# A decoder layer with a mixture of experts: tiny matmuls interleaved with transposes, one weight load held back, places ahead of gates, bias products moved, last load in quarters

**Profile.** The page is one execution under the profiler, slowest core; times in us unless marked ns, Lnnn a source line. Parts: engine busy times, 40 slices in busy tenths (PEclk is TensorE's granted clock), DMA queues, the critical chain, the costliest instruction groups (busy, mean ns, idle before and its releaser), DMA issues.

```text
span 1354.1 us, 18851 instructions
## 1 busy us (share of the span) xinstructions
PE 1279.0 (94%) x7746; PEld 643.5 (48%) x7746; DVE 401.7 (30%) x971; ACT 167.8 (12%) x394; POOL 14.5 (1%) x16
## 2 busy tenths in 40 slices
PE   6999999899999999999999899999989999999897
PEld 3558888778865344333433334343333434434332
DVE  4334577412343222222312212231221222222212
ACT  0003344332101000000000000000000000000000
POOL 0200000000000000000000000000000000000000
PEclk9999999999998999999999899999989999999999
DMA  9541113211668899999999999999999999999996
GB/s 367 206 180 63 63 63 113 76 65 65 264 275 351 350 427 427 427 427 428 427 427 428 427 428 427 427 428 427 428 427 428 427 427 427 429 426 428 427 426 294
DMA packets 33639, 456.24 MB, mean 337 GB/s; under 512 B 4126, under 2 KB 4510, under 8 KB 6206
## 3 DMA queue, kind: packets, MB, share of 16 engines
q1 hardware_dynamic: 33598, 455.64, 80.6%
HBM read 454.58 MB, written 1.05 MB: 336 GB/s over the span
## 4 chain that ended last, share of the span: by engine, by line
PE 74%; DMA 23%; DVE 1%; issue 1%; SPq 0%; ACT 0%; POOL 0%; DVEq 0%; POOLq 0%
PE banks L1388 71%; DMA arena<-experts 22%; PE banks L1391 4%; DVE arena L1089 1%; DMA arena<-x 0%; SPq L515 0%; DVE arena L670 0%; DVE arena L651 0%; ACT arena L1188 0%; DVE arena L664 0%; POOL arena L613 0%; DVE arena L1160 0%; DVE arena L1168 0%; ACT arena L1364 0%; SPq L506 0%
## 5 line engine op out<-in xcount | busy, mean ns | idle before, releaser
L1388 PE MATMUL banks<-arena 128*64 128x512 f32 (+9 forms) x7210 | 1214.0, 442 | 59.0 <-DMA arena<-experts 39.6
L1388 PEld LDWEIGHTS banks<-arena 128*64 128x64 f32 (+5 forms) x7210 | 585.2, 154 | 623.0 <-issue 593.6
L1160 DVE COPY arena<-banks 128x512 f32<-128x512 f32 x32 | 22.1, 692 | 367.7 <-PE banks L1388 367.7
L1126 DVE TENSOR_TENSOR arena<-banks,arena 128x512 f32<-128x512 f32 x64 | 44.1, 689 | 209.8 <-PE banks L1391 209.8
L1391 PEld LDWEIGHTS banks<-arena 128*128 128x128 f32 (+2 forms) x536 | 60.1, 140 | 82.5 <-issue 80.4
L1366 ACT ACTIVATE arena<-arena 128x256 f32<-128x256 f32 x64 | 26.6, 416 | 572.4 <-DVE arena L1130 572.4
L1391 PE MATMUL banks<-arena 128*128 128x128 f32 (+2 forms) x536 | 85.8, 285 | 11.8 <-DVE arena L664 11.1
L1364 ACT COPY arena<-banks 128x512 f32<-128x512 f32 x64 | 37.5, 586 | 267.8 <-PE banks L1388 267.8
L1089 DVE TENSOR_TENSOR arena<-banks,arena 128x512 f32<-128x512 f32 x32 | 22.1, 692 | 97.5 <-PE banks L1388 97.5
L1134 DVE SCALAR_TENSOR_TENSOR arena<-arena 128x256 f32<-128x256 f32 x64 | 27.3, 426 | 17.9 <-ACT arena L1366 17.9
L1137 DVE SCALAR_TENSOR_TENSOR arena<-arena 128x256 f32<-128x256 f32 x64 | 27.3, 427 | 2.2
(11 more groups left out here) (168 smaller groups left out, 248.5 us busy)
## 6 DMA issues: line engine op xcount, KB each, us to landing
arena<-experts SPq DMA_DIRECT2D x192, 2048.0 KB, 24.4
arena<-weights SPq DMA_DIRECT2D x22, 2048.0 KB, 8.1
arena<-x SPq DMA_DIRECT2D x2, 512.0 KB, 4.5
arena<-mem SPq DMA_DIRECT2D x1, 1024.0 KB, 13.9
arena<-x SPq DMA_DIRECT2D x1, 1024.0 KB, 17.4
out<-arena SPq DMA_DIRECT2D x2, 512.0 KB, 2.9
arena<-const SPq DMA_DIRECT2D x1, 942.5 KB, 11.8
arena<-up SPq DMA_DIRECT2D x2, 256.0 KB, 17.2
```

The costliest lines, as they stand in the source:

```text
L1126: eng.tensor_tensor(hb.rearrange("p (g c n) -> p g c n", g=2, c=4), psum[:, 6, :].rearrange("p (c g n) -> p g c n", g=2, c=4), bc(bias, 3, ...
L1160: eng.tensor_copy(osb, psum[:, 7, :]).then_inc(s["bank7_out"], 1)
L1388: return pe.matmul(o, lhsT, rhs, start=start, stop=stop, skip_group_check=True)
```

**Starting point.**

| what | value |
|---|---|
| time, median of 3 runs | 1355.44 us (1355.29 to 1357.98) |
| time of the profiled execution, and its span | 1356.35 us, 1354.1 us |
| TensorE (PE) busy | 1279.0 us, 94% of the span |
| VectorE (DVE), ScalarE (ACT), GpSimd (POOL) busy | 401.7, 167.8, 14.5 us |
| moved from HBM | 454.58 MB, of which 192 expert units of 2048 KB |
| the chain that ended last, by engine | PE 74%, DMA 23%, DVE 1%, issue 1% |

**Reference program.**

```python
def reference(...):
    h = rmsnorm(x, g_mix[l])
    q_nsa, kv_nsa, gate_nsa, p_rwkv, q_mem, merge_logits = _split(h @ w_in[l], IN_SPLITS)
    o_a, o_b, o_m = nsa_mixer(...), rwkv7_mixer(p_rwkv, ...), memory_mixer(...)
    branches = jnp.einsum('nbsc,ncd->bsnd', jnp.stack([o_a, o_b, o_m], axis=0), w_branch[l])
    gates = jax.nn.sigmoid(merge_logits + b_merge[l]).reshape(B, S, N_BRANCHES, D)
    x = x + jnp.sum(gates * branches, axis=2) @ w_out[l]
    x = x + moe_ffn(rmsnorm(x, g_ffn[l]), ...)

# rwkv7_mixer: the recurrence
    def step(state, inp):
        r_t, w_t, k_t, v_t, a_t, b_t = inp
        sa = jnp.einsum('bhvk,bhk->bhv', state, a_t)
        state = (state * w_t[:, :, None, :] + sa[..., None] * b_t[:, :, None, :]
                 + v_t[..., None] * k_t[:, :, None, :])
        return state, jnp.einsum('bhvk,bhk->bhv', state, r_t)

# moe_ffn
    logits = (t @ router_w + router_b)
    top_v, top_i = lax.top_k(logits, 4)
    gate = jnp.sum(jax.nn.one_hot(top_i, 32) * jax.nn.softmax(top_v)[..., None], axis=1)
    for e in range(32):
        hid = t @ w1[e] + b1[e]
        x_glu, x_lin = jnp.minimum(hid[:, ::2], 7), jnp.clip(hid[:, 1::2], -7, 7)
        act = x_glu * jax.nn.sigmoid(1.702 * x_glu) * (x_lin + 1.0)
        out = out + gate[:, e:e + 1] * (act @ w2[e] + b2[e])
```

**Change tried.** Five parts. (1) The core's first products A1, A, KR and Rb are ordered with transposes between them, all behind the last of the four inputs; the transposes of the attention outputs and of `a` go around M1; banks are given by hand; four of the merge steps that filled between M1 and the levels go behind UW and rhat. (2) The load of the weights "merge5" waits also for the UW product of the second half. (3) In the router, the keeping of x in PSUM (`x1_kept(1)`) comes ahead of the ranks, and VectorE makes the places Pk before it normalises the gates. (4) The products with the second biases go from the first expert's stage to the third's. (5) The last expert's last unit comes in four loads of a quarter each, each with its own semaphore.

```diff
@@ -179,6 +179,17 @@
     return jobs
 
 
+CORE_BANKS = {("A1", 0): 6, ("A1", 1): 7, ("vtok", 0): 1, ("vtok", 1): 2, ("A", 0): 0, ("A", 1): 5,
+              ("tok", "k", 0): 3, ("tok", "k", 1): 4, ("KR", 0, 0): 6, ("KR", 1, 0): 7, ("KR", 0, 1): 1, ("KR", 1, 1): 2,
+              ("tok", "b", 0): 0, ("tok", "b", 1): 5, ("Rb", 0): 3, ("Rb", 1): 4, ("oaT", 0): 6, ("oaT", 1): 7,
+              ("M1", 0): 0, ("M1", 1): 1, ("omT", 0): 2, ("omT", 1): 5, ("ta", 0): 3, ("ta", 1): 4}
+
+
+def core_jobs():
+
+    return list(CORE_BANKS)
+
+
 JOBS = ([("hT", q, t) for t in range(TT) for q in range(2)] + [("q", t) for t in range(TT)]
         + [("mT", q, t) for t in range(TT) for q in range(2)] + [("kc", t) for t in range(TT)]
         + [(w, t) for w in ("vg", "qm") for t in range(TT)] + [("kcT",)]
@@ -187,12 +198,7 @@
         + [("qkT", t, q) for t in range(TT) for q in range(3)]
         + [("memT", w, t) for w in "qk" for t in range(TT)] + [("cT",)]
         + attention_jobs()
-        + [("vtok", t) for t in range(TT)]
-        + [("tok", "k", t) for t in range(TT)] + [("ta", hh) for hh in range(2)] + [("tok", "b", t) for t in range(TT)]
-        + [(w, hh) for w in ("A1", "A") for hh in range(2)] + [("KR", hh, t) for hh in range(2) for t in range(TT)]
-        + [("Rb", hh) for hh in range(2)]
-        + [("oaT", t) for t in range(TT)] + [("omT", t) for t in range(TT)]
-        + [("M1", e) for e in range(2)] + merge_jobs("levels") + [("KV", e) for e in range(2)] + inverse_jobs()
+        + core_jobs() + merge_jobs("levels") + [("KV", e) for e in range(2)] + inverse_jobs()
         + [("UW", c, t) for t in range(TT) for c in range(2)] + [("rhat", e) for e in range(2)]
         + [("Q", e) for e in range(2)] + [("PT", c) for c in (1, 2)]
...
@@ -516,6 +523,8 @@
                              ).then_inc(expert_in[j][k], 16)
 
             for n, name in enumerate(W1_UNITS[:-2]):
+                if name == "merge5":
+                    filled(sp, ("UW", 1, 1))
                 if n == W1_AT["branch1"]:
                     filled(sp, ("Y", 1))
                     for half in range(2):
@@ -597,8 +606,12 @@
                     with sp.Fori(1, NE // 2) as i:
                         for k in range(2):
                             reload_expert(k, r * NE + i * 2 + k, i * 2 + k, i * 2 + (k - 1))
-            for j in (W2_AT, W2_AT + 1):
-                reload(1, rounds * NE - 1, NE - 1, j)
+            reload(1, rounds * NE - 1, NE - 1, W2_AT)
+            sp.wait_ge(s["o_full"], rounds * NE)
+            for c in range(4):
+                sp.dma_start(unit_slots[W2_AT + 1][1][:, c * D:(c + 1) * D],
+                             ins["experts"][NE - 1, W2_AT + 1][:, c * D:(c + 1) * D]
+                             ).then_inc(expert_in[W2_AT + 1][1] if c == 3 else s[f"last{c}_in"], 16)
             for t in range(TT):
                 sp.wait_ge(s["y_left"], t + 1)
                 sp.wait_ge(s["y_right"], t + 1)
@@ -1064,10 +1077,6 @@
                 settle()
                 do(eng.tensor_tensor_reduce(gat[:, t], ex[:, t], sel[:, t], 1.0, 0.0, ALU.mult, ALU.add,
                                             es[:, t:t + 1]))
-            settle()
-            do(eng.reciprocal(er, es))
-            settle()
-            do(tt(gat, gat, bc(er, 2, NE), ALU.mult), s["gat_done"])
 
             full(("rank",))
             rank = B(("rank",))[:, 0:TT * NE].rearrange("p (t e) -> p t e", t=TT)
                     do(ins_, s["P_ready"]) if (k, t) == (1, TT - 1) else do(ins_)
+            settle()
+            do(eng.reciprocal(er, es))
+            settle()
+            do(tt(gat, gat, bc(er, 2, NE), ALU.mult), s["gat_done"])
+
+            settle()
             for r in range(ROUNDS):
                 if r:
@@ -1289,18 +1304,20 @@
                 full(job)
                 free(cp(dst, B(job).rearrange("p (a n) -> p a n", n=dst.shape[-1])), job)
 
-            for t in range(TT):
-                copied(tok["k"][:, t], ("tok", "k", t))
+            def channels_of_heads(w, dst):
+                for t in range(TT):
+                    full((w, t))
+                    free(cp(dst[:, :, t * P:(t + 1) * P], B((w, t)).rearrange("p (c n) -> p c n", c=4)), (w, t))
+
+            for w in "kb":
+                for t in range(TT):
+                    copied(tok[w][:, t], ("tok", w, t))
+            channels_of_heads("oaT", oaT)
+            for e in range(2):
+                copied(Mm[:, e], ("M1", e))
+            channels_of_heads("omT", omT)
             for hh in range(2):
                 copied(Ka[:, hh], ("ta", hh))
-            for t in range(TT):
-                copied(tok["b"][:, t], ("tok", "b", t))
-            for w, dst in (("oaT", oaT), ("omT", omT)):
-                for t in range(TT):
-                    full((w, t))
-                    free(cp(dst[:, :, t * P:(t + 1) * P], B((w, t)).rearrange("p (c n) -> p c n", c=4)), (w, t))
-            for e in range(2):
-                copied(Mm[:, e], ("M1", e))
             for e in range(2):
                 copied(KV[:, e], ("KV", e))
@@ -1639,12 +1656,76 @@
                 for ins_, job in zip(last, jobs):
                     fill(ins_, job)
 
+            def products(w, left, right, flip=False):
+
+                pairs((w, 0), (w, 1))
+                last = {}
+                for t in range(TT):
+                    for j in range(4):
+                        for hh, e, c in QUADS:
+                            last[hh] = mm(at(c if flip else e, (w, hh), (4 * t + j) * CH),
+                                          til[left][HALF[hh], j, chunk(t, e)], til[right][HALF[hh], j, chunk(t, e)])
+                filled_both((last[0], last[1]), ((w, 0), (w, 1)))
+
+            def key_products(t):
+
+                pairs(("KR", 0, t), ("KR", 1, t))
+                last = {}
+                for j in range(4):
+                    for hh, e, c in QUADS:
+                        last[hh] = mm(at(e, ("KR", hh, t), j * P, P).rearrange("p (w n) -> p w n", w=2),
+                                      til["k"][HALF[hh], j, chunk(t, e)],
+                                      two_of(HALF[hh], region + j * S + t * P + e * CH, til_a_at - region))
+                filled_both((last[0], last[1]), (("KR", 0, t), ("KR", 1, t)))
+
+            def head_rows(w, src):
+                for t in range(TT):
+                    use((w, t))
+                    flat = src[:, t].rearrange("p h d -> p (h d)")
+                    for c in range(4):
+                        last = turn(B((w, t))[:, c * P:(c + 1) * P], flat[:, c * P:(c + 1) * P])
+                    fill(last, (w, t))
+
+            pe.wait_ge(s["tilde_done"], 4)
+            products("A1", "a", "b")
             for t in range(TT):
                 token_major(("vtok", t), pp[:, 8:12, :], t)
-            pe.wait_ge(s["tilde_done"], 1)
+            products("A", "a", "b", True)
             for t in range(TT):
                 token_major(("tok", "k", t), til["k"], t)
-            pe.wait_ge(s["tilde_done"], 3)
+            key_products(0)
+            token_major(("tok", "b", 0), til["b"], 0)
+            key_products(1)
+            token_major(("tok", "b", 1), til["b"], 1)
+            products("Rb", "b", "r")
+
+            def heads_of(hh, j):
+                return slice(hh * DH, hh * DH + DH)
+
+            def by_chunk_half(w, product):
+
+                pairs((w, 0), (w, 1))
+                last = {}
+                for t in range(TT):
+                    for j in range(4):
+                        for hh, e, c in QUADS:
+                            last[e] = product(hh, e, c, t, j, 4 * t + j)
+                filled_both((last[0], last[1]), ((w, 0), (w, 1)))
+
+            pe.wait_ge(s["values_done"], 1)
+            head_rows("oaT", osum)
+
+            filler = [(ct, c, k) for ct in MERGES["levels"] for c in range(2) for k in range(KD)]
+
+            def fill_in(n):
+
+                for _ in range(n):
+                    ct, c, k = filler.pop(0)
+                    channel_step(("merge", ct), f"merge{ct // 4}", ct % 4, c, k)
+
+            taken(pe, ("A1", 1))
+            by_chunk_half("M1", lambda hh, e, c, t, j, b: turn_at(at(c, ("M1", e), b * CH), T1[HALF[e], hh, b, :], HALF[e]))
+            head_rows("omT", omem)
             pairs(("ta", 0), ("ta", 1))
             for t in range(TT):
...
-
-            def fill_in(n):
-
-                for _ in range(n):
-                    ct, c, k = filler.pop(0)
-                    channel_step(("merge", ct), f"merge{ct // 4}", ct % 4, c, k)
-
-            taken(pe, ("A1", 1))
-            by_chunk_half("M1", lambda hh, e, c, t, j, b: turn_at(at(c, ("M1", e), b * CH), T1[HALF[e], hh, b, :], HALF[e]))
-            fill_in(6)
+            fill_in(2)
             taken(pe, ("KR", 1, 1))
             taken(pe, ("vtok", 1))
@@ -1761,14 +1784,14 @@
                                      Mm[HALF[c], e, b, :],
```

(70 more changed lines are left out.)

**After the run.** Faster: a run takes 0.53% less time than it did.

The changed kernel takes 1348.56 us (median of 5 runs, 1346.06 to 1349.74) against 1355.29 us before (5 runs, 1352.68 to 1357.98): ratio 0.9947, 95% interval 0.9933 to 0.9960, so 6.7 us faster.

The account below looks back on a forecast made before the run. The end was taken to hang on the unbroken stream of expert weights at 427 GB/s, so on how early TensorE reaches the first experts. Core 4.5, router 0.8 and biases 0.7 sum to 6.0 us: 1349.4 us, range 1344.5 to 1353.5.

Parts of the forecast that it names:

- The stream of expert weights passes on what is gained ahead of it: Experts: from about 475 us weights move unbroken at 427 GB/s; the end is that moment plus a fixed time.
- The last load in quarters: Last expert's last unit: no visible change expected, since TensorE hardly had to wait for it.
- Core, 4.5 us forecast: Core: removing both TensorE gaps is worth 7 us; 4.5 counted, since a gap can reappear in the tiny products.
- interleaving should shrink the first gap: Core at 260 to 265 us, TensorE busy 2.74 of 5.00 us: interleaving should reduce this idle of over 2 us.
- about 2 us of idle and 1 to 1.5 us of clock: Core: each gap idles TensorE over 2 us, and the lower granted clock after it costs another 1 to 1.5 us.
- the second gap: Core at 300 to 305 us, TensorE busy 2.77 of 5.00 us: the held load should move away from it.
- the keeping of x fills an idle of 2.03 us: Router before the ranks: the idle takes in x1_kept, whose four passes at half clock take 3.4 us.
- the gates, now behind the places, open a new one: Router: gathering stands behind the gates, which VectorE finishes after the places, so a new idle of about 2 us arises.
- Router, 0.8 us forecast: Router: 0.8 us net gain from x1_kept filling the idle, against a new idle and a possibly lower clock.
- the clock would sink again: Router: the clock may sink again during gathering, after the new idle of about 2 us.
- Biases, 0.7 us forecast: First experts: moving the biases lets a down-projection's loads be issued earlier, worth about 0.7 us.
- one stretch of 2 us with a share of 0.72: First experts at 472 to 474 us: the only DMA idle there that moving the biases could recover, 0.6 us.

**Why the prediction of 1349.4 us was right, and where its steps were not.**

The forecast was 6.0 us of gain, to 1349.4 us within 1344.5 to 1353.5; measured were 1348.56 us and a gain of 6.7 us. The main cause of the gain is the wait put ahead of one 2 MB weight load. With that wait alone, two lines in the load queue, the kernel before went from 1355.27 to 1351.51 us, and with everything changed but the wait it took 1351.68 instead of 1348.56 us. The other four parts together account for the remaining 3 us (1351.51 to 1348.56), and no time resolves what any one of them is worth.

**The stream of expert weights passes on what is gained ahead of it: right.** The changed kernel's profiled execution reached the branch products 5.0 us sooner (375.30 against 380.33 us), the last expert's third unit landed 10.1 us sooner (1318.35 against 1328.48), and from there to the end it took 25.65 against 25.62 us. The last load in quarters thus brought nothing, as forecast: TensorE ran the last down-projection in one piece of 7.09 us in both.

**Core, 4.5 us forecast: the sum right, the first half's reason wrong.** TensorE's two idles over 2 us each came with a 2 MB load. The second load, held back, left TensorE busy for 5.00 of 5.00 us in the kernel before, where it had been 2.77; freed again in the changed kernel, it brought back an idle of 2.81 us and a clock at 0.82 and 0.84 behind it. Moving the first load from 254 to 264 us moved its idle of 1.54 us from 260.14 to 268.66 us. So these idles come with the loads, and the order of the products sets only their size. The step that failed is "interleaving should shrink the first gap", as a gain: it did shrink (2.51 to 1.54 us), but with the whole order undone the way from the core's first copy to the branch products was 120.61 us, against 120.76 with it, and the time 1348.35 against 1348.56 us. The levels start 2.25 us sooner in the new order, but 1.8 us of it is given back behind them, where four steps of the merge projection that had run ahead of them now stand. Over five traces with the second load held, three in the new order and two in the old, the order is worth some 0.6 us on that way (120.25 against 120.84 us on average), which no time resolves. The held load is worth 4.4 us between those milestones (125.47 to 121.06), half of it idle and half the slow clock behind it, where I had counted about 2 us of idle and 1 to 1.5 us of clock; freed again in the changed kernel, it cost 3.2 us there (120.76 to 123.95). That the core's sum of 4.5 us came out is thus partly luck: nearly all of it came from the second gap.

TensorE waits there for nothing that the profile names, and the rows point to its own instructions. Matmuls of 17 ns each (99 records in 1.73 us) use them up faster than anything else here, and the instruction queue moved 32 packets of together 0.52 MB, 16 KB each, through the same DMA engines as the load. The eight traces have 16 such idles of over 0.2 us in the core, and each ends 2.2 to 2.8 us behind one of these packets. Beside a load the packet comes late: in the kernel before none moved from 293.2 to 301.55 us, and TensorE stood from 301.61 to 303.84 us; with the load held they came at 293, 298 and 302 us, and it did not stand. The Trainium skill, "Runtime: NRT & Kernel Launch", section "Instruction fetch mechanics", says that a sequencer fetches its next block of 16 KiB through a DMA queue of its own while it runs the present one; the size of the packets agrees. It also calls this fetch mostly hidden; here, among tiny matmuls, 16 idles end behind such a packet. Six of the 16 idles, of 0.25 to 1.05 us, stood over 4 us behind any load, at a DMA share of 0.02 or less, so tiny matmuls seem to outrun their instructions by themselves too, and a load makes it worse. No run changed the fetch, and the packets do not say whose instructions they carry, so this last link rests on timing; that the second load causes the idle near 300 us is shown.

**Router, 0.8 us forecast: too small.** Two things were put against each other: the keeping of x fills an idle of 2.03 us, and the gates, now behind the places, open a new one. The new idle was 1.45 us, not 2, and the clock stayed at 1.00 through gathering, so gathering started 53.3 us after the branch products instead of 56.3: 3.0 us. With the keeping alone put back, the idle of 2.03 us, the clock of 0.50 and a start at 56.2 us were back, so the gain hangs on the keeping's place; VectorE's new order without it is worth 0.1 us. The wrong step is that the clock would sink again, though it can: in two of the five profiled executions with this router it did, to 0.50 while gathering, which cost 1.6 us each. And only the trace shows the 3 us: with the keeping put back the time was 1348.49 us, unchanged within an interval of about 2.5 us.

**Biases, 0.7 us forecast: half of what it was.** They take TensorE about 3.8 us, but the gain is bounded by how long the DMA engines run dry for want of the next issue. I read one stretch of 2 us with a share of 0.72; the stretch ahead of it, with a share of 0.95, belonged to it, and the rate is the better measure (262 GB/s in each of the two, where 430 is full, 1.6 us together). With the biases put back the stretches fell to 295 and 229 GB/s, and the stream's end came 1.4 us later than in an execution with the same clock while gathering. The time moved by 1.2 us, which the intervals do not resolve.

**The sum.** By the traces it is 4.7 us in the core, 5.1 us behind it (3.7 go with the keeping and 1.4 with the biases) and 0.3 us upstream, 10.1 us in all; the medians say 6.7. The bytes agree with the 5.1 us: against 428 GB/s the DMA engines lost 4.7 us of moving between 50 and 70 us after the first branch product before, and 1.3 us in the changed kernel (4.65 with the keeping put back); in the 40 us behind that they lost 1.7 us before and 0.1 us after (1.7 with the biases put back). The profiled pair was a lucky one: 1356.35 us against a median of 1355.29, and 1346.06, the fastest of five, against 1348.56. Single executions do differ that much: the first vector copy of the core, ahead of all changes, came between 253.0 and 258.3 us in eight of them. But in this pair it differs by only 0.3 us, so where the typical executions lose the other 3.4 us is not shown. A part of the agreement between 6.0 and 6.7 us is therefore chance: by the traces two terms were undersized.

**What to carry to other kernels.**

A large load that starts beside a run of tiny matmuls stalled TensorE here for 2 to 3 us and cost almost as much again in clock, and where a load has slack, a wait that moves it to long matmuls is a cheap cure; look for idle that nothing in the profile ends, with a DMA share near 1 just ahead, and then for the last packet of the instruction queue. Where an idle of TensorE can't be avoided, put work into it that has to be done anyway: it pays twice when the clock would fall behind the idle. When the end hangs on a saturated stream, count the gain in bytes not moved while the queue was empty, over all neighbouring stretches, and when single executions differ by several us, measure between milestones of the program.

**What the runs showed of the hardware.**

The granted clock stood at 0.50 or 1.00 in every stretch of 2 us that lay clear of a change, 1.2 or 2.4 GHz. It fell after the 2.03 us idle before the ranks in all three traces that had one (the kernel before, the one with the keeping put back, and the one before with the merge5 load held), and after the idle of 2.23 or 2.81 us near 300 us in both that had one (0.72, and 0.82 and 0.84). After the shorter 1.45 us it fell in two of five traces. After the idle of 2.51 to 2.72 us at 260 us it fell in one of three (0.85 and 0.81 in the kernel before; 1.00 with the core order undone and with the merge5 load held alone), and after the 1.54 us beside the first load in one of two (0.66 at 270 to 275 us with that load held, 1.00 in the changed kernel). The Trainium skill, "TensorE: Matmul & The Clock Gate", section "Part 1: The HAM clock gate", says that the gate knows only half and full rate; the traces agree. The same program with the same idle can thus pay 1.6 us more or not, from one execution to the next.

While TensorE ran tiny matmuls, it resumed from 16 idles 2.2 to 2.8 us behind a 16 KB packet of the instruction queue. A 2 MB load put these packets 7.5 to 8.4 us apart (293.2 and 301.55 us before; 297.75 and 305.25 us with the held load freed; 260.1 and 267.95 us with the first load held too); without one they came 3.2 to 6 us apart there. Six of the idles, up to 1.05 us long, had no load beside them.

The idle of 1.54 us at the first load's old place and at its new one was equal to the hundredth, but other executions of the same order showed 0.71, 0.71 and 0.23 us, so that equality may be chance.
